# Layer 1's bias table loaded in three parts by heads

### What does this kernel compute?

```python
def mix_odd(h, pos, past, j, W):
    z = h @ W['w_in_odd'][j]
    q, k, v, qi, ki, wi = split_cols(z, [...])
    ...
    o = dsa_attend(q, qi, wi, k_all, v_all, ki_all, pos, kpos, topk, W['rel_bias'])
    return o @ W['w_out_odd'][j], k, v, ki

def dsa_attend(...):
    score = einsum(relu(qi . ki), wi)             # indexer
    _, idx = lax.top_k(score, topk)
    bias = rel_bias[rel_bucket(sel_pos - q_pos)]
    s = q . k[idx] * DSA_SCALE + bias
    return softmax(s) . v[idx]

def trunk(x, c, past, W):
    mod = silu(c) @ W['w_ada'][l] + W['b_ada'][l]  # shift, scale, gate
    ...
```

### Which lines change?

The first transfers take heads 2 to 5 and wait for all quarters of the late chunks (`quartered`) and the summed index scores; heads 6 and 7 follow at the last low split, as before; heads 0 and 1 come last, behind `turned` and `ki_out`. The block ahead of the attention waits for twelve transfers instead of eight.

```diff
-                        pool.wait_ge(bl, 2 * 16 * P // COPIES)
+                        pool.wait_ge(bl, 3 * 16 * P // COPIES)
...
-FREE_HEADS = 6
+KEY_HEADS, FREE_HEADS = 2, 6
...
-                sp.wait_ge(S["turned"], len(late_chunks))
+                sp.wait_ge(S["quartered"], QUARTERS * len(late_chunks))
                 sp.wait_ge(S["summed"], HEADS * len(sels))
-                sp.wait_ge(S["ki_out"], 32)
-                for to, src in toeplitz(m, btile, P, TP, heads=(0, FREE_HEADS)):
+                for to, src in toeplitz(m, btile, P, TP, heads=(KEY_HEADS, FREE_HEADS)):
                     sp.dma_start(to, src).then_inc(bias_loaded, 16)
                 sp.wait_ge(S["w_lo"], ODD_TILES)
                 for to, src in toeplitz(m, btile, P, TP, heads=(FREE_HEADS, HEADS)):
+                    sp.dma_start(to, src).then_inc(bias_loaded, 16)
+                sp.wait_ge(S["turned"], len(late_chunks))
+                sp.wait_ge(S["ki_out"], 32)
+                for to, src in toeplitz(m, btile, P, TP, heads=(0, KEY_HEADS)):
                     sp.dma_start(to, src).then_inc(bias_loaded, 16)
                 sp.wait_ge(S["moved"], UNITS)
```

### What does the profiler show before the change?

The page is one execution under the profiler, slowest core; times in us unless marked ns, Lnnn a source line. Parts: engine busy times, 40 slices in busy tenths (PEclk is TensorE's granted clock), DMA queues, the critical chain, the costliest instruction groups (busy, mean ns, idle before and its releaser), DMA issues. The chain is left out here.

```text
span 3065.2 us, 44970 instructions
## 1 busy us (share of the span) xinstructions
PE 2913.7 (95%) x17193; PEld 2575.1 (84%) x17193; DVE 1470.1 (48%) x2535; ACT 903.2 (29%) x1802; POOL 422.4 (14%) x682
## 2 busy tenths in 40 slices
PE   7999899989999999999989998997999999999996
PEld 3556657778899999999978687777879999999995
DVE  1023566533744444444462887653275435335344
ACT  1113343221521120211132687763052112021112
POOL 0000000000011111111100143661001111111110
PEclk8999989989999999999999998999999999999998
DMA  8440000011011111111121056002011111111111
GB/s 330 133 164 1 21 8 1 1 48 35 28 46 43 49 43 53 42 42 53 30 92 38 35 176 191 2 8 98 28 35 48 42 48 45 45 48 42 55 35 59
DMA packets 53438, 179.48 MB, mean 59 GB/s; under 512 B 7208, under 2 KB 15976, under 8 KB 48264
## 3 DMA queue, kind: packets, MB, share of 16 engines
q1 hardware_dynamic: 50944, 173.85, 17.1%
q10 hardware_dynamic: 2344, 3.61, 0.6%
HBM read 163.31 MB, written 13.51 MB: 58 GB/s over the span
## 5 line engine op out<-in xcount | busy, mean ns | idle before, releaser
L675 PE MATMUL ps<-t_hh,t_wh 128*128 128x352 f32 x2112 | 682.0, 323 | 3.4 <-DVE t_hl L450 3.4
L675 PE MATMUL ps<-t_hl,t_wh 128*128 128x352 f32 x2112 | 677.0, 321 | 0.0
L675 PE MATMUL ps<-t_hh,t_wlo 128*128 128x352 f32 x2112 | 676.8, 320 | 0.0
L787 DVE TENSOR_TENSOR t_wlo<-t_wraw,t_wh 128x1024 fp32r<-128x1024 f32 (+2 forms) x152 | 164.7, 1084 | 755.4 <-POOL t_wh L652 755.4
L675 PEld LDWEIGHTS ps<-t_hh,t_wh 128*128 128x128 f32 x2112 | 396.2, 188 | 4.5 <-DVE t_hl L450 4.3
L675 PEld LDWEIGHTS ps<-t_hl,t_wh 128*128 128x128 f32 x2112 | 396.9, 188 | 0.2
L675 PEld LDWEIGHTS ps<-t_hh,t_wlo 128*128 128x128 f32 x2112 | 395.9, 187 | 0.0
L761 ACT ACTIVATE t_u<-ps 128x320 f32<-128x320 f32 (+1 forms) x352 | 122.9, 389 | 910.1 <-PE ps L675 852.2
L675 PE MATMUL ps<-t_sh,t_wh 128*128 128x352 f32 x1056 | 341.4, 323 | 2.2 <-DVE t_xT L862 1.7
L675 PE MATMUL ps<-t_sl,t_wh 128*128 128x352 f32 x1056 | 340.7, 323 | 0.0
L675 PE MATMUL ps<-t_sh,t_wlo 128*128 128x352 f32 x1056 | 340.7, 323 | 0.0
(11 more groups left out here) (337 smaller groups left out, 4690.4 us busy)
## 6 DMA issues: line engine op xcount, KB each, us to landing
t_wraw<-in_wfi SPq DMA_DIRECT2D x88, 512.0 KB, 3.6
t_wada<-in_wada SPq DMA_DIRECT2D x32, 1024.0 KB, 6.6
t_bdsa<-in_wada SPq DMA_DIRECT2D x32, 512.0 KB, 5.6
t_wraw<-in_wfo SPq DMA_DIRECT2D x32, 384.0 KB, 3.1
t_wraw<-in_wfo SPq DMA_DIRECT2D x32, 320.0 KB, 2.9
t_bdsa<-in_wo SPq DMA_DIRECT2D x15, 512.0 KB, 8.3
t_xT<-in_xT SPq DMA_DIRECT2D x1, 4224.0 KB, 20.3
x_scratch<-t_xT SPq DMA_DIRECT2D x1, 4224.0 KB, 12.4
```

The source lines that it names most:

```text
L675: mm = nc.tensor.matmul(ps[:, bank, 0:NT], w[:, b, k], x[:, slots[k], cols], start=k == n == 0, stop=k == total - 1 and n == 2)
L787: nc.vector.tensor_tensor(wlo[:, b, 0:k], raw[:, b, 0:k], wh[:, b, 0:k].bitcast(F32), ALU.subtract) \
```

### How long did it take before?

| what | value |
|---|---|
| median of 3 runs (lowest, highest) | 3072.9 us (3067.8, 3074.62) |
| profiled execution's own time | 3066.99 us |
| its span | 3065.2 us |
| mean granted TensorE clock | 0.966 |
| TensorE busy | 2913.7 us, 95% |
| VectorE busy | 1470.1 us, 48% |
| ScalarE busy | 903.2 us, 29% |
| GpSimd busy | 422.4 us, 14% |

### What did the forecast say?

Layer 1's attention was taken to wait for its 4 MB bias table, then for the stores' issue and two block ends. Start 7.6 us earlier plus 1 us of clock: 3072.9 - 8.6, about 3064 us, range 3059 to 3069.

### Did it help?

The kernel needs nearly the same time, 0.31% less.

| what | before | after |
|---|---|---|
| median (lowest, highest), 6 runs each | 3073.57 us (3066.2, 3075.23) | 3062.61 us (3059.15, 3065.65) |
| profiled execution's own time | 3066.99 us | 3059.33 us |
| its span | 3065.2 us | 3057.5 us |
| TensorE busy | 2913.7 us, 95% | 2916.5 us, 95% |
| TensorE's gap ahead of layer 1's attention | 11.81 us | 3.19 us |

The ratio of after to before is 0.9969, 95% interval 0.9955 to 0.9983: faster by 0.31%, which is 9.5 us (5.2 to 13.8); the two medians lie 11.0 us apart. (The before column has three runs more than the table ahead of the prediction.)

The account below looks back on a forecast made before the run.

Parts of the forecast that it names:

- The table's arrival: Ahead of layer 1's attention: issued from 1866.7, the 4 MB bias table is in at 1887 to 1889, ahead of 1891.2.
- What ends last then: Before layer 1's attention: stores' issue, 1893.74, plus two block ends of 0.6 us each; attention starts 7.6 us earlier.
- The clock: Around layer 1's attention start: idle near 4 us may just escape half clock; 1 to 3 us possible, 1 us counted.
- The other side: Table transfers slow search and projection, or stores hold up attention's first blocks: costs 10 us, 3075; chance of slower 0.03.

### Why the prediction came out, and where it missed

**The cause.** Layer 1's attention waited for its 4 MB bias table, and the change takes that wait off the path by issuing 3 MB of it 12 us earlier, as soon as the room is free. TensorE's idle time between projection and attention fell from 11.81 to 3.19 us, which is 8.62 us of the 9.5 us (5.2 to 13.8) that the ratio gives: 0.9969, interval 0.9955 to 0.9983, with medians of 3073.57 and 3062.61 us. With the three parts kept and only the early issue undone the kernel was back at the time of before, ratio 1.0006 (0.9993 to 1.0018), and the idle time at 12.07 us; with 1 MB of the four issued early it was 6.46 us; with 3 MB not loaded at all 3.20 us, ratio 0.9978.

**The table's arrival: right.** It was to be in by 1887 to 1889 us at the 205 GB/s of the trace before. It had landed by 1891.2 in an execution that ran 1.98 us late by then, so by 1889.2 on the old scale, at the late end of that range and 2 us ahead of the last projection tile's move. The first part left 0.09 us behind the last condition matmuls, the last readers of its room, as forecast.

**What ends last then: right in kind, 1 us off in size.** The issue of the output stores and two block ends were to put the start 7.6 us earlier; it was 8.62. The stores' issue took 1.80 us (1893.19 to 1894.99) where the 2.53 us of before had been carried over, 1.65 us of it for one small store that was issued while the table was still moving. The two block ends took 0.87 us (1894.99 to 1895.86) for the 1.2 estimated. That the stores are the limit is shown: with them issued behind the start the idle time fell from 3.19 to 1.23 us.

**The clock: this step failed.** The prediction expected that an idle time near 4 us "may just escape" the fall to half clock and counted 1 us for it, out of 1 to 3. The idle time was 3.19 us and the granted clock fell all the same, near 1897.1, when the attention had been running for 1.3 us. It stayed at half for 6.8 us of the attention instead of 9.8; the attention took 171.5 us for 171.8, so the term was 0.3 us. The fall does not need one long pause: with the idle time filled down to 0.94 us by matmuls whose result nothing reads, the clock still fell, behind 5.1 us in which TensorE was busy for 2.1 and idle for at most 1.33 at a stretch. The price was not what failed: 9.8, 6.8 and 3.4 us at half clock went with 171.8, 171.5 and 171.1 us, which makes an estimated 1.2 us for the whole 9.8, near the 1 us that was counted and well under 3. TensorE busy for 8.1 of 10 us at half clock looks like more than that. Why it is not is read from the traces and was not shown by a run: a matmul that takes longer eats idle time in blocks that wait for VectorE's maximum and ScalarE's exponential in turn (back at full clock, from 1906 to 1910 us after the change, TensorE was busy for only 3.10 of 4.00 us). The table of clock levels of the Trainium skill's page "TensorE: Matmul & The Clock Gate" (Part 1) has 1.2 and 2.4 GHz as the two levels, and the windows here, 0.50 and 1.00 with mixed values only where a window spans a change, agree.

The two misses, +1.0 us on the start and -0.7 us on the clock, nearly cancel; 3064 us against 3062.61 measured is closer than its terms were, and that much of the agreement is luck.

**The other side: not seen.** The strongest way to a slower kernel was to be traffic beside the search and the projection, or stores so near to the attention's own loads that they hold up its first blocks. From the last condition matmuls to ScalarE's last move it is 25.96 us whether 2.2 MB moved in that stretch (before), 4.2 MB (after) or 1.05 MB (with 3 MB of the table not loaded). The attention, with the stores nearer, took 171.5 us for 171.8.

### What carries over to other kernels?

Where a transfer into reused room ends last, look for the part of that room whose last reader is earliest, and give each part its own wait; what it saves is the bytes moved ahead of the late release, over the rate that the trace shows, until the next thing on the path is met (1.05 MB moved ahead, 5.1 us at 205 GB/s, took 5.35 us off the idle time here). Splitting is only the means: the Trainium skill's "Perfetto Trace Analysis" (DMA Optimizations) says that splitting transfers "may allow some to start sooner", and the runs here agree with just that word, since the same split with no earlier start gave 1.0006. Do not book a clock bonus for a shorter pause alone: here the clock fell with every pause down to 0.94 us, with work behind it that left TensorE idle for much of the time. Whether denser work there would have kept the clock, no run shows.

### What did the runs show of the hardware?

- The granted clock fell, in the pause or in the attention's first blocks, whether TensorE had paused for 11.8, 6.5, 3.2, 1.2 or 0.9 us, and each time 3.6 to 5.5 us behind its last matmul ahead of that pause. A shorter pause only made the part of the attention that ran at half clock shorter (9.8 us to 3.4 us).
- The table moved at 202 to 216 GB/s with the DMA engines' share at 1.0, while the stores and loads of keys and values on the same queue, around the first blocks of the attention, brought the rate to 386 GB/s over ten microseconds before the change and to 459 GB/s in one after it, at a like share. The Trainium skill's "DMA: Bandwidth & Descriptors" (Bandwidth) measured 341 GB/s for a 1 MB load to 128 partitions, issued from GpSimd; the table's rate lies well below that. What makes it slow (its overlapping rows, or 32 partitions to a transfer) stays open.
- The same store of 32 rows took the sync engine 1.65 us to issue while the table was still moving in the kernel before, and 0.92 us in the kernel after, when the table had landed.
- In the seven traces here the projection's last matmul ended between 1886.8 and 1899.3 us, and the first of its late condition matmuls had started between 1757.0 and 1769.4 us: a spread of 12 us, more than the change is worth, that arises well ahead of the table's transfers. Its cause stays open.
